# Reordering the tiles of an attention exponential stage and moving its filler work, on 8 cores

### Which function is being tuned?

```python
def ssd_scan(...):           # branch A: chunked state-space scan
    decay  = exp(where(causal, seg, -inf))
    attn   = scores * decay
    y_diag = attn @ x_dt
    states = ...;  prev = running sum of states, decayed from chunk to chunk
    y      = y_diag + (C @ prev) * exp(a_cs) + x * d_skip

def stick_breaking(q, k, v): # branch B
    logits   = q @ k.T * scale
    log_fail = where(mask, log_sigmoid(-logits), 0)
    between  = reverse_cumsum(log_fail) - log_fail
    w        = where(mask, exp(log_sigmoid(logits) + between), 0)
    return w @ v

def hybrid_layer(x, ...):
    h = rmsnorm(x);  proj = h @ w_in     # all inputs of both branches
    y_ssd = gated_norm(ssd_scan(...)) @ w_ssd_proj
    y_sb  = (stick_breaking(q, k, v) * silu(z)) @ w_sb_proj
    merged = g_ssd * y_ssd + g_sb * y_sb
    return x + rmsnorm(merged @ w_out)
```

### What does the change do?

In phase 1 the first tile of a group gets its cumulative matmuls first, and they open the accumulation in the slot; its scores are added after them. The second tile keeps the old order. Micros and projection filler are placed ahead of the v products instead of behind them. A group without a TensorE micro gets a budget of 512 columns instead of 1024; a softplus step gets twice its tile's width (256 to 1024) instead of 768. The copy of the scan's state to bf16 moves from phase 0 to phase 1; the decay subtraction and clamp of a chunk move to the end of the phase 1 before; the decay exponentials start one group later. The dt projection uses another PSUM bank.

```diff
@@ dt_proj @@
-            proj_tok(wz, [B_wz[2]], 1024, 16, t, ps[6][:, t * 16:(t + 1) * 16], 6)
+            proj_tok(wz, [B_wz[2]], 1024, 16, t, ps[1][:, t * 16:(t + 1) * 16], 1)
...
@@ statea(g), in ssd_lists @@
             aux_done(b)
+
+        def prevb(g):
+            if c == NT - 1:
+                return
             K.op("act", lambda e: e.activation(out=prevbf[:, GS[g]], in_=prev[:, GS[g]], func=AF.Copy),
                  r=[B_prev[g]], w=[B_prevbf[g]])
...
-        sp_ = [[(sub, 0)], [(sub, 1), (scores,)], [(mscf,)], [(lim, 0), (lim, 1)], [(yoff, 0), (xwf,)], [(yoffm, 0)],
-               [(yoff, 1), (yinit, 0)], [(yoffm, 1)], [(state, 0)], [(statea, 0)], [(state, 1), (yinit, 1)], [(statea, 1)],
-               [(yadd, 0)], [(yadd, 1)], [(nextload,)]]
-        ex_ = [[(expo, 0)], [(expo, 1), (attn, 0)], [(attn, 1)], [(diag, 0)], [(diaga, 0)], [(diag, 1)], [(diaga, 1), (gate, 0)],
-               [(gate, 1), (sq, 0), (nextseg,)], [(sq, 1)], [(norm, 0), (norm, 1)], [], [(tr,)], [(ev,)]]
-        return sp_, ex_
+        pre_ = [[(sub, 0)], [(sub, 1)], [(lim, 0), (lim, 1)]]
+        sp_ = [[(scores,)], [(mscf,)], [(yoff, 0)], [(yoffm, 0)], [(yoff, 1), (xwf,)], [(yoffm, 1)], [(yinit, 0)],
+               [(state, 0)], [(statea, 0)], [(state, 1), (yinit, 1)], [(statea, 1)], [(yadd, 0)], [(yadd, 1)], [(nextload,)]]
+        ex_ = [[], [(expo, 0)], [(expo, 1), (attn, 0)], [(attn, 1), (nextseg,)], [(diag, 0), (prevb, 0)], [(diaga, 0)],
+               [(diag, 1), (prevb, 1)], [(diaga, 1), (gate, 0)], [(gate, 1), (sq, 0)], [(sq, 1)], [(norm, 0), (norm, 1)], [],
+               [(tr,)], [(ev,)]]
+        if c == 0:
+            sp_ = [[], [], []] + pre_ + sp_
+        return pre_, sp_, ex_
...
@@ prep_qk @@
-                start=True, stop=T["ph"] == 0, skip_group_check=True),
+                start=not T.get("cumfirst"), stop=T["ph"] == 0 or "cumfirst" in T, skip_group_check=True),
...
-    def prep_cum(T):
+    def prep_cum(T, ahead):
         q0, idx = T["q0"], T["idx"]
+        if ahead:
+            T["cumfirst"] = True
...
-                ps[b0 + a_][:, q0:512], lhsT=CB(CI_NEGGE), rhs=sap[:, a_, :], start=False, stop=(idx == 0),
+                ps[b0 + a_][:, q0:512], lhsT=CB(CI_NEGGE), rhs=sap[:, a_, :], start=ahead, stop=(idx == 0 and not ahead),
...
-                    ps[b0 + a_][:, q0p:512], lhsT=CB(CI_NEGONES), rhs=So[:, a_, :], start=False, stop=True,
+                    ps[b0 + a_][:, q0p:512], lhsT=CB(CI_NEGONES), rhs=So[:, a_, :], start=False, stop=not ahead,
...
@@ main loop @@
                 while queue:
                     run_micro(queue.pop(0))
+                if lists:
+                    for m_, k_ in zip(lists[0][0], (9, 10, 11)):
+                        ex_[k_] = ex_[k_] + m_
                 queue += ex_
         if ph == 0:
             for T in grp:
                 prep_qk(T)
-        for T in (groups[gi - 2] if gi >= 2 else []):
-            post(T)
         if ph == 1:
             used = run_micro(queue.pop(0)) if queue else False
             if first:
                 bg_step(grp[0]["hp"], 4 * 512)
             elif not used:
-                bg_step(grp[0]["hp"], 2 * 512)
+                bg_step(grp[0]["hp"], 512)
+        for T in (groups[gi - 2] if gi >= 2 else []):
+            post(T)
+        if ph == 1:
+            for T in grp:
+                sums(T)
+            prep_cum(grp[0], True)
             for T in grp:
                 prep_qk(T)
-            for T in grp:
-                sums(T)
-            for T in grp:
-                prep_cum(T)
+            prep_cum(grp[1], False)
...
         if grp and ph == 0:
-            bg_step(grp[0]["hp"], 768)
+            bg_step(grp[0]["hp"], 2 * (512 - grp[0]["q0"]))
```

More of the change, by code:

```diff
@@ L591, in dt_proj @@
         for t in range(NT):
-            proj_tok(wz, [B_wz[2]], 1024, 16, t, ps[6][:, t * 16:(t + 1) * 16], 6)
-        K.op("dve", lambda e: e.tensor_tensor(out=dts[:, 0, :, :], in0=ps[6][:, 0:NT * 16].rearrange("p (t h) -> p t h", t=NT),
+            proj_tok(wz, [B_wz[2]], 1024, 16, t, ps[1][:, t * 16:(t + 1) * 16], 1)
+        K.op("dve", lambda e: e.tensor_tensor(out=dts[:, 0, :, :], in0=ps[1][:, 0:NT * 16].rearrange("p (t h) -> p t h", t=NT),
                                               in1=hv[:, 0:16].unsqueeze(1).to_broadcast([128, NT, 16]), op=ALU.add),
-             r=[B_ps[6], B_hv], w=[B_dts] + B_xbuf)
+             r=[B_ps[1], B_hv], w=[B_dts] + B_xbuf)
         K.op("dve", lambda e: e.tensor_scalar(out=dts[:, 2, :, :], in0=dts[:, 0, :, :], scalar1=-1.0, scalar2=None, op0=ALU.mult),
@@ L1089, in build @@
     queue = []
-    chunk = [0]
+    lists = [ssd_lists(c) for c in range(NT)]
     for gi in range(len(groups) + 2):
@@ L1098, in build @@
             if ph == 0:
-                sp_, ex_ = ssd_lists(chunk[0])
-                chunk[0] += 1
+                pre_, sp_, ex_ = lists.pop(0)
                 queue += sp_
```

### What did one profiled run look like?

How to read it: one execution, slowest core, us unless ns; L and a number is a source line. 1 busy time by engine, 2 the same in 40 slices (tenths; PEclk the granted TensorE clock), 3 DMA queues, 4 the chain that set the end, 5 groups by cost and what they waited for, 6 DMA issues and landing times.

```text
span 1495.9 us, 22674 instructions; the slowest of 8 cores (1484.8 to 1495.9 us)
## 1 busy us (share of the span) xinstructions
PE 1286.3 (86%) x7112; PEld 539.3 (36%) x7236; DVE 833.3 (56%) x1386; ACT 858.8 (57%) x1081; POOL 106.6 (7%) x187
## 2 busy tenths in 40 slices
PE   2778987889889879889879889888777989999997
PEld 1434444323234323233323333323223434444443
DVE  2566852756756766766766666676563222322356
ACT  5446652776776776686776676777674321212122
POOL 2200000001000001000000000001001000000022
PEclk9989998999999999999999999998879999999999
DMA  9732664312121313121211012015103952153263
GB/s 238 121 72 53 106 141 103 63 35 52 53 49 42 63 34 67 39 48 56 50 34 62 29 35 62 29 35 103 44 15 72 215 108 29 15 71 29 71 225 155
DMA packets 117635, 109.34 MB, mean 73 GB/s; under 512 B 67984, under 2 KB 96016, under 8 KB 117520
## 3 DMA queue, kind: packets, MB, share of 16 engines
q1 hardware_dynamic: 65376, 83.51, 18.1%
q0 software_dynamic: 52144, 24.38, 14.2%
HBM read 103.81 MB, written 28.44 MB: 88 GB/s over the span
## 4 chain that ended last, share of the span: by engine, by line
PE 62%; ACT 18%; issue 8%; DVE 6%; DMA 5%; SPq 0%; ACTq 0%; DVEq 0%; POOL 0%; POOLq 0%
PE ps L311 15%; PE ps L1013 9%; ACT wtb L1063 9%; PE ps L1023 7%; PE ps L1029 5%; PE ps L396 5%; ACT spF L1063 4%; PE ps L1241 4%; PE ps L1210 4%; PE ps L317 4%; PE ps L1215 4%; PE ps L1080 3%; PE ps L377 3%; ACT spD L1063 2%; DMA wst<-w_in 2%
## 5 line engine op out<-in xcount | busy, mean ns | idle before, releaser
L1063 ACT ACTIVATE wtb<-ps 128x1024 bf16<-128x1024 f32 (+2 forms) x320 | 272.0, 893 | 186.4 <-PE ps L1029 172.9
L1013 PE MATMUL ps<-qT,kT 64*128 64x512 bf16 (+3 forms) x1280 | 235.5, 369 | 105.2 <-ACT wtb L1063 35.1
L311 PE MATMUL ps<-hT,wst 128*128 128x512 bf16 x1128 | 262.2, 385 | 17.8 <-DMA wst<-w_in 4.9
L1063 ACT ACTIVATE spF<-ps 128x1024 bf16<-128x1024 f32 x192 | 184.4, 1036 | 19.4 <-PE ps L1013 19.2
L1013 PEld LDWEIGHTS ps<-qT,kT 64*128 64x128 bf16 x1280 | 69.4, 93 | 280.9 <-issue 275.9
L311 PEld LDWEIGHTS ps<-hT,wst 128*128 128x128 bf16 x1152 | 113.0, 99 | 155.9 <-issue 26.9
L396 PE MATMUL ps<-hT,wst 128*128 128x512 bf16 x467 | 149.4, 396 | 12.5 <-DVE yB L842 8.7
L1029 PE MATMUL ps<-Ssum,cb 128*128 128x512 bf16 (+2 forms) x512 | 143.0, 361 | 0.0
L1224 ACT ACTIVATE gs<-ps,bgate 128x512 f32<-128x512 f32 x64 | 44.0, 688 | 172.4 <-PE ps L311 139.6
L1227 DVE TENSOR_TENSOR tt<-ps,gs 128x512 f32<-128x512 f32 x64 | 44.2, 691 | 160.2 <-ACT gs L1224 160.2
L1048 DVE TENSOR_TENSOR Ssum<-Ssum,spF 128x1024 bf16<-128x1024 bf16 x168 | 115.6, 688 | 15.1 <-DVE Ssum L1048 6.7
(11 more groups left out here) (124 smaller groups left out, 1521.6 us busy)
## 6 DMA issues: line engine op xcount, KB each, us to landing
seg<-cs_rows SPq DMA_DIRECT2D x32, 512.0 KB, 4.3
wst<-w_in POOLq DMA_DIRECT2D x32, 256.0 KB, 5.5
wst<-w_in POOLq DMA_DIRECT2D x5, 1024.0 KB, 13.2
region<-x SPq DMA_DIRECT2D x8, 512.0 KB, 13.3
xmore<-x SPq DMA_DIRECT2D x8, 512.0 KB, 13.8
sz_rows<-zst SPq DMA_DIRECT2D x16, 256.0 KB, 2.3
xs_rows<-xst SPq DMA_DIRECT2D x16, 256.0 KB, 3.2
xsc<-xs_rows SPq DMA_DIRECT2D x16, 256.0 KB, 2.9
```

What stands on the lines that cost most here:

```text
L311: K.op("pe", lambda e, c=c: e.matmul(ps[bank][:], lhsT=wt[:, c, coff:coff + 128], rhs=hT[:, c, g * 512:(g + 1) * 512], start=(c == 0), sto ...
L1013: K.op("pe", lambda e, a_=a_, pr=pr: e.matmul(ps[b0 + a_][:, q0:512], lhsT=kT[par][pr, c * 128:(c + 1) * 128], rhs=qT[par][pr, qs:qs + nq] ...
L1063: K.op("act", lambda e: e.activation(out=dst, in_=psall[:, b0:b0 + 2, q0:512], func=fn), r=[B_ps[b0], B_ps[b0 + 1]], w=[bd])
```

### How long did it take before?

| | |
|---|---|
| median of 3 runs | 1500.86 us (1499.24 to 1586.84) |
| profiled execution, its own time | 1497.82 us |
| span of its slowest core | 1495.9 us (cores: 1484.8 to 1495.9) |
| TensorE matmul busy | 1286.3 us, 86% of the span |
| VectorE busy | 833.3 us, 56% |
| ScalarE busy | 858.8 us, 57% |
| share of the chain that ended last | TensorE 62%, ScalarE 18% |

### What happened to the run time?

Faster: a run takes 3.9% less time than it did.

The kernel after takes 1444.07 us (median of 4 runs, 1441.25 to 1467.22), against 1500.05 us before in the same comparison: a ratio of 0.9613, with a 95% interval of 0.9569 to 0.9657.

The account below looks back on a forecast made before the run. Exponential stages were taken as bound by an almost always busy TensorE together with a dependency loop; 25 + 24 + 19 less about 8 gave about 60 us saved, so 1440 us, range 1410 to 1474.

Parts of the forecast that it names:

- the loop: Exponential stages: second tile's exponential, scores, first tile's cumulative matmuls, its exponential; breaking this was to save 25 of TensorE's 35.1 us waits.
- The filler's 24 us: Exponential stages: one 512-column projection matmul instead of two in filled groups, about 7 times in 16 stages, saving 24 to 33 us.
- The 5 us that the prediction set aside for work on demand: Smaller fill budget of a head pair leaves part of the last projection to be done on demand, costing some 5 us.
- 19 us were predicted for the state copies: Two state copies of 0.63 us in each of 15 softplus stages move to stages where ScalarE idles, saving 19 us.
- the 8 set against it: About 8 us deducted from the summed gains for what doesn't fit.

### Why was the prediction right, and which terms of it were not?

**The main cause: the loop.** The measured gain of 56 us (1500.05 to 1444.07) comes first of all from the order of the accumulation in the first tile's slot. Before, the slot was opened by scores, both tiles' scores stood ahead of all cumulative matmuls in TensorE's order, and the second tile's scores had to wait for its bank. So one tile's exponential led over the other tile's cumulative matmuls to the next exponential, and a full group took 3.59 us. Putting the old order back into the changed kernel cost 45 us (1488.72); the new order alone in the kernel before brought 36 us (1462.3 against 1498.61), nearly all of it in the exponential stages, 512.6 to 476.9 us on one core. The granted clock is not behind it: it was 1.00, the upper level, in an exponential stage of the kernel before (613.2 to 646.1 us), of the one with the new order alone (603.2 to 634.3) and of the kernel after (581.4 to 610.5). The prediction named this mechanism, and it is shown.

**The size given to the loop was wrong.** The prediction took 25 us, from the 35.1 us that score matmuls waited for exponentials. That row counts something else. About 13.5 of its 35.1 us are waits near the start of a stage, which the change leaves (17.8 us in the kernel after), and 24.1 us of waits for exponentials remain in all; on the other hand filler covered part of the loop's wait. Without half of the filler and with the old order, the recorded wait was 65.7 us and the stages just as long. The term was 36 to 45 us. What showed the loop was ScalarE's gap of 1.66 us per full group, which stood there with two projection matmuls in the group, with the scan's small matmuls, and with no projection at all; what sizes it is the period of 3.59 us against TensorE's own work in a group, 3.46 us with two projection matmuls and 3.25 with one.

**The filler's 24 us were counted wrongly.** The prediction said that one projection matmul less in a group shortens it, because TensorE is almost always busy. While the loop set the period this brought next to nothing: with the old order and the smaller budgets a stage took 31.6 to 31.8 us, with the old order and the old budgets 31.9. With the new order it brings about 1 us per stage (30.0 to 29.1), and that is more than given back: two exponential stages grow to 33.5 us and more by value projections done on demand, so that the 16 are 6 us shorter in all, and the softplus stages grow by 10 us (350.3 to 360.7, means of eight cores). With the old budgets the changed kernel took 1432 to 1437 us in four executions (mean 1434.8), against 1435 to 1445 with the new (mean 1441.2); so this part of the change cost about 6 us. No interval could be had for it, but the stages of the trace point the same way in both measurements. The 5 us that the prediction set aside for work on demand were too few: on core 2 the two long stages were 9 us over their neighbours.

The Trainium skill has a warning on this, in "Perfetto Trace Analysis", section "Identifying the Most-Contended Engine": matmul busy time is no good measure of how close a kernel is to its limit, because pipelined matmuls look smaller in a trace. The trace agrees that it is no good measure: TensorE showed 86% busy, and the order of issue alone still took 36 us off with the same matmuls.

**The scan's steps: the size held, in part by luck.** 19 us were predicted for the state copies; all steps together were worth 17.6 us (1461.63 with the steps at their old places), or 21 by the mean span of the cores. The reason was richer than stated: 30 copies of 0.63 us are 19 us, and in front of them ScalarE stood idle for 20.4 us in the kernel before until VectorE had the state ready, which the prediction did not count. With the old places the softplus stages took 25 us more (386.1 against 360.7, means of eight cores), less than copies and waits together. How much of it belongs to the copies and how much to the subtraction and clamp was not separated. The later start of the decay exponentials gave nothing that shows: on core 2 the exponential stages were 471.9 us with the old places and 473.6 with the new.

**A term was missing.** The dt projection's other bank takes away a wait of 7.8 us of TensorE before the attention. The first softplus tile starts 7 us earlier (244.1 against 251.4, means of eight cores, and 251.3 with the bank put back), of which 3 to 6 us reach the end. The prediction left this line of the diff out of its sum.

**The sum.** 25 + 24 + 19 less 8 gave 60 us, and 56 were measured. That is close because errors cancel, and so it is partly luck: the loop was worth 11 to 20 us more than predicted; the moved filler was to bring 24 less the 8 set against it, 16, and lost about 6, which is 22 less; an unlisted part brought 3 to 6 more. In steps the times do add up: the new order alone took the kernel from 1498.61 to 1462.3 us; with the scan's steps, the bank and the earlier place of micros and filler, at the old budgets, it took 1434.8; the new budgets then gave back 6, to 1441.2. Micros and filler ahead of the v products were never run alone, so what that place is worth is not shown.

### What carries over to other kernels?

A gap that keeps its length while the work beside it changes, as the 1.66 us here, points to a loop of dependencies. Look in the kernel's own trace for a stretch without the filler: if its period is the same, as the 3.59 us here, moving filler will bring little until the loop is broken, and the order within the accumulation slot is the thing to try. When an accumulation has operands that are ready early and a slot that comes free late, let the early slot take its long part first, and leave only the late slot's work behind the wait.

Recorded waits of an engine that takes filler do not size the loop: here they fell by 11 us, from 35.1 to 24.1, where breaking the loop was worth 36 or more. Set the loop's period against the engine's own work in it. A smaller filler budget must still cover the work by the time each consumer asks for it, not only in total.

### What did the runs show of the hardware that was not expected?

The copy of 0.63 us on ScalarE cost about as much again in its place in the queue: in the kernel before ScalarE waited 20.4 us before 14 of the 30 copies for VectorE's state. And four score matmuls, of 64 rows each, held TensorE for 0.54 us when issued together without a wait (after, 586.72 to 587.26), against 0.67 us in the kernel before (633.56 to 634.23, the row of which shows no wait). So, it seems, part of a wait can hide in a row of several matmuls.
